# Prompt softmax attention: the forget bias added by VectorE with the maximum, and two heads' key scores in a row

## Chip, cores, metric

The kernel runs on one core of a Trainium2 chip. The metric is the device time of one execution, in microseconds. It works in fp32 throughout. TensorE is PE in the rows (its weight loads PEld), VectorE is DVE, ScalarE is ACT, GpSimd is POOL, SyncE is SP.

## The reference, cut to what matters

Two layers of a decoder trunk run on a prompt of 512 tokens and on 8 sample sequences of 4 tokens. Each layer has a mixer of three branches, their merge, and an expert stage. The change touches one branch, "forgetting attention" over the prompt: 8 heads of 64, causal softmax attention, to whose scores a cumulated log-forget term is added.

```python
def _fox_attend(q, Fq, pos_q, k, v, Fk, pos_k):
    s = jnp.einsum("bthd,bshd->bhts", q, k) * (HB_DIM ** -0.5)
    s = s + (Fq[..., :, None] - Fk[..., None, :])
    s = jnp.where(pos_k[None, :] <= pos_q[:, None], s, -jnp.inf)
    p = jax.nn.softmax(s, axis=-1)
    return jnp.einsum("bhts,bshd->bthd", p, v)
```

F is the running sum of log-sigmoid gates, one per head and token. The term Fq is the same for all keys of a query, so the softmax does not depend on it; only -Fk has to be added.

## The kernel before

Everything is feature-major: q and k of the prompt lie as 4 slots of 128 partitions (`QBs`, `KBs`), two heads of 64 in each, the even head on partitions 0 to 63 and the odd one on 64 to 127. PSUM is `PS`, 8 banks of 512 fp32 columns. Each engine has its own program; they are ordered by counting semaphores (`Sig`), and the order of work is written out by hand, with no planner. A layer (a loop of two passes) does: conditioning, input projection, recurrent branch, conv and delta-net branch with the gate products woven in, head norms, then prompt attention (lines 901 to 969 on TensorE), sample attention, merge, output, experts.

Prompt attention of a layer: the values are first turned token-major (L907, copied by ScalarE through its helper at L1787). Then 32 items j follow, query block i = j // 8 (128 queries, (i + 1) x 128 keys) and head h = j % 8:

- `fox_scores(j)` on TensorE, three products into one of the banks 0, 1, 7: q by k over 64 rows (L919), the causal mask of the diagonal block as identity by `neg` over 128 rows (L920), and minus the forget row of head h, as a broadcast column over 16 rows (L921). It waits until the exp of item j - 3 has read the bank.
- `fox_max(j)` on VectorE: the negated maximum of the row (L1518), into one of 3 columns of `nmx`.
- exp on ScalarE with that bias and a summed output, into W[5] or W[6] (L1921). It waits for the maximum and for the turn of item j - 2 (L1920).
- `fox_probs_t(j)` on TensorE: i + 1 transposes of 128 columns (L930); VectorE copies them to W[7] or W[8] (L1541).
- `fox_out(j)` on TensorE: the turned probabilities by the values, i + 1 products of 64 columns (L941).

An fp32 product is two matmul instructions in the trace; a transpose is one. TensorE's order for item j is: turn j, scores j + 3, values j - 1. After all heads of a block VectorE scales the output by the reciprocal sums (`fox_scale`, L1528), TensorE turns it (`fox_out_t`, L952, after the item with h = 2 of the next block), and ScalarE copies it over `QBs` (L1917), ahead of the exp of the item with h = 4 (L1915). VectorE takes the maxima two items ahead of its copies.

Of the kernel before, what the change touches and what calls it, by code (L numbers as in the profile page):

```python
# [19 lines left out]
ALU = mybir.AluOpType  # L20
ACT = mybir.ActivationFunctionType
# [3 lines left out]
AX = mybir.AxisListType  # L25

P = 128
# [3 lines left out]
TP, NSEQ, TS = 512, 8, 4  # L31
# [5 lines left out]
HB = 8  # L37
# [7 lines left out]
LOWEST = -3.0e38  # L45
# [119 lines left out]
def build(nc, a, o):  # L165
    sb = lambda name, shape, dt=F32: nc.alloc_sbuf_tensor(name, shape, dt)
    AR = sb("arena", [P, NAR])
    xT = sb("xT", [P, DC, T])
    hflat = sb("hT", [P, DC * T])
# [4 lines left out]
    ident = sb("ident", [P, P])  # L174
# [11 lines left out]
    PS = nc.alloc_psum_tensor("PS", [P, 8, 512], F32)  # L186
# [46 lines left out]
    OHI = [AR[:, C_OH + 1024 + 512 * i:C_OH + 1024 + 512 * (i + 1)].rearrange("p (t j) -> p t j", t=4) for i in range(2)]  # L233
    EGL = RO[:, 2, 400:448].rearrange("p (h n) -> p h n", h=H)
    CT = RO[:, 1, 0:400].rearrange("p (n k r) -> p n k r", n=5, k=5)
    nmx = sb("nmx", [P, 3])
    RC = sb("RC", [P, 4])
    rtmp = sb("rtmp", [P, TSA])
    CO = RO[:, 2, 0:324].rearrange("p (n t) -> p n t", n=12)
    iota16 = iota[:, 0:16]  # L240
    NTS = [(i * P, P) for i in range(NT)] + [(TP, TSA)]

    init_ld, init_v, init_c = (nc.alloc_semaphore(n) for n in ("init_loads", "init_bounds", "init_silu"))
# [44 lines left out]
    fv_mm, fv_cp = Sig("fox_vtok_mm", 5), Sig("fox_vtok_ready", 5)  # L288
    fs_mm, fs_nm, fs_ex = Sig("fox_scores_mm", 32), Sig("fox_max_ready", 32), Sig("fox_probs_ready", 32)
    fp_mm, fp_cp, fo_mm = Sig("fox_probs_t_mm", 32), Sig("fox_probs_t_ready", 32), Sig("fox_out_mm", 32)  # L290
    fn_r, ft_mm, ft_cp = Sig("fox_out_scaled", 4), Sig("fox_out_t_mm", 4), Sig("fox_out_t_ready", 4)
    fx_r = Sig("fox_qk_ready", 1)
    pt_ld = Sig("page_table_loaded", 16)
# [245 lines left out]
    def _(pe):  # L539
        mm = nc.tensor.matmul  # L540
        tr = nc.tensor.transpose
# [43 lines left out]
        with pe.Fori(0, L) as l:  # L585
# [15 lines left out]
            for m in range(48):  # L601
                i = tr(PS[:, 7, m * 9:(m + 1) * 9], MT[:, m * P:(m + 1) * P], ident[0:9, 0:9])
# [43 lines left out]
            for n, (lv, p) in enumerate(blocks):  # L646
# [7 lines left out]
                for h in range(H):  # L654
                    i = mm(PS[0:w, 4 + n % 4, h * w:(h + 1) * w], Ks[:, h, c0:c0 + w], Qs[:, h, c0:c0 + w], start=True, stop=True)
# [8 lines left out]
            for p in range(5):  # L664
# [11 lines left out]
                if p < NT:  # L676
# [3 lines left out]
                    for h in range(H):  # L680
# [4 lines left out]
                        i = mm(PS[:, 6 + p % 2, hs], kt[:, hs], vt[:, hs], start=True, stop=True)  # L685
# [223 lines left out]
            pe.wait_ge(fv_cp.sem, fv_cp.at(l, 5))  # L909
            pe.nop(nofuse=True)  # L910

            def fox_scores(j):
                i, h = j // HB, j % HB
                hp, N = slice(64 * (h % 2), 64 * (h % 2) + 64), (i + 1) * P
                if j >= 3:
                    pe.wait_ge(fs_ex.sem, fs_ex.at(l, j - 2))
                    pe.nop(nofuse=True)
                b = (0, 1, 7)[j % 3]
                mm(PS[:, b, 0:N], QBs[hp, h // 2, i * P:(i + 1) * P], KBs[hp, h // 2, 0:N], start=True, stop=False)  # L919
                mm(PS[:, b, i * P:N], ident[:, :], cn("neg"), start=False, stop=False, skip_group_check=True)  # L920
                mm(PS[:, b, 0:N], cn("nsel")[0:16, h:h + 1].to_broadcast([16, P]), R_F[:, 0:N], start=False, stop=True).then_inc(fs_mm.sem, 1)  # L921

            def fox_probs_t(j):
                pe.wait_ge(fs_ex.sem, fs_ex.at(l, j + 1))
                pe.nop(nofuse=True)
                if j >= 2:
                    pe.wait_ge(fp_cp.sem, fp_cp.at(l, j - 1))
                    pe.nop(nofuse=True)
                for k in range(j // HB + 1):
                    t_ = tr(PS[:, 2 + j % 2, k * P:(k + 1) * P], W[5 + j % 2][:, k * P:(k + 1) * P], ident[:, :])  # L930
                t_.then_inc(fp_mm.sem, 1)

            def fox_out(j):
                i, h = j // HB, j % HB
                pe.wait_ge(fp_cp.sem, fp_cp.at(l, j + 1))
                pe.nop(nofuse=True)
                if h == 0 and i >= 2:
                    pe.wait_ge(fn_r.sem, fn_r.at(l, i - 1))
                    pe.nop(nofuse=True)
                for k in range(i + 1):  # L940
                    t_ = mm(PS[:, 4 + i % 2, h * 64:(h + 1) * 64], W[7 + j % 2][:, k * P:(k + 1) * P], W[k][:, h * 64:(h + 1) * 64],  # L941
                            start=(k == 0), stop=(k == i))
                t_.then_inc(fo_mm.sem, 1)

            def fox_out_t(i):
                pe.wait_ge(fn_r.sem, fn_r.at(l, i + 1))
                pe.nop(nofuse=True)
                if i:
                    pe.wait_ge(ft_cp.sem, ft_cp.at(l, i))
                    pe.nop(nofuse=True)  # L950
                for c in range(4):
                    t_ = tr(PS[:, 6, c * P:(c + 1) * P], W[10][:, c * P:(c + 1) * P], ident[:, :])  # L952
                t_.then_inc(ft_mm.sem, 1)

            for j in range(3):
                fox_scores(j)
            for j in range(4 * HB):
                fox_probs_t(j)
                if j + 3 < 4 * HB:
                    fox_scores(j + 3)  # L960
                if j:
                    fox_out(j - 1)
                if j >= HB and j % HB == 2:
                    fox_out_t(j // HB - 1)
            fox_out(4 * HB - 1)
            fox_out_t(3)

            pe.wait_ge(ft_cp.sem, ft_cp.at(l, 4))
# [174 lines left out]
    def _(v):  # L1143
# [94 lines left out]
        with v.Fori(0, L) as l:  # L1238
# [275 lines left out]
            def fox_max(j):  # L1514
                v.wait_ge(fs_mm.sem, fs_mm.at(l, j + 1))
                v.nop(nofuse=True)
                N = (j // HB + 1) * P
                NV.tensor_reduce(nmx[:, j % 3:j % 3 + 1], PS[:, (0, 1, 7)[j % 3], 0:N], AX.X, ALU.max, negate=True).then_inc(fs_nm.sem, 1)  # L1518

            def fox_scale(i):  # L1520
                v.wait_ge(fo_mm.sem, fo_mm.at(l, HB * (i + 1)))
                v.nop(nofuse=True)
                if i:
                    v.wait_ge(ft_mm.sem, ft_mm.at(l, i))
                    v.nop(nofuse=True)
                NV.reciprocal(rs8[:, i % 2, :], rs8[:, i % 2, :])
                v.drain()
                tt(W[10].rearrange("p (h d) -> p h d", h=HB), PS[:, 4 + i % 2, :].rearrange("p (h d) -> p h d", h=HB),  # L1528
                   bc(rs8[:, i % 2, :].unsqueeze(2), [P, HB, 64]), ALU.mult).then_inc(fn_r.sem, 1)

            fox_max(0)
            fox_max(1)
            for j in range(4 * HB):
                if j + 2 < 4 * HB:
                    fox_max(j + 2)
                v.wait_ge(fp_mm.sem, fp_mm.at(l, j + 1))
                v.nop(nofuse=True)
                if j >= 2:
                    v.wait_ge(fo_mm.sem, fo_mm.at(l, j - 1))
                    v.nop(nofuse=True)  # L1540
                cp(W[7 + j % 2][:, 0:(j // HB + 1) * P], PS[:, 2 + j % 2, 0:(j // HB + 1) * P]).then_inc(fp_cp.sem, 1)  # L1541
                if j and j % HB == 0:
                    fox_scale(j // HB - 1)
            fox_scale(3)

            QBD = wide(2, 1024).rearrange("p (q c m) -> p q c m", q=NSEQ, c=4)
# [238 lines left out]
    def _(s_):  # L1785
# [29 lines left out]
        with s_.Fori(0, L) as l:  # L1815
# [93 lines left out]
            for p in range(5):  # L1909
                w = NTS[p][1]  # L1910
                s_.wait_ge(fv_mm.sem, fv_mm.at(l, p + 1))
                copy(W[p][0:w, :], PS[0:w, p % 2, :]).then_inc(fv_cp.sem, 1)
            for j in range(4 * HB):
                i, h = j // HB, j % HB
                if h == 4 and i:  # L1915
                    s_.wait_ge(ft_mm.sem, ft_mm.at(l, i))
                    copy(QBs[:, :, (i - 1) * P:i * P], PS[:, 6, :].rearrange("p (c t) -> p c t", c=4)).then_inc(ft_cp.sem, 1)  # L1917
                s_.wait_ge(fs_nm.sem, fs_nm.at(l, j + 1))
                if j >= 2:
                    s_.wait_ge(fp_mm.sem, fp_mm.at(l, j - 1))  # L1920
                act(W[5 + j % 2][:, 0:(i + 1) * P], PS[:, (0, 1, 7)[j % 3], 0:(i + 1) * P], ACT.Exp, bias=nmx[:, j % 3:j % 3 + 1],  # L1921
                    accum_out=rs8[:, i % 2, h:h + 1]).then_inc(fs_ex.sem, 1)
            s_.wait_ge(ft_mm.sem, ft_mm.at(l, 4))
            copy(QBs[:, :, 3 * P:4 * P], PS[:, 6, :].rearrange("p (c t) -> p c t", c=4)).then_inc(ft_cp.sem, 1)

            def seq_exp(q):
                s_.wait_ge(qs_nm.sem, qs_nm.at(l, q + 1))
# [184 lines left out]
```

## Time and profile before

| | us |
|---|---|
| runs (3), median | 6506.03 (6500.93 to 6507.33) |
| profiled execution, time | 6507.38 |
| profiled execution, span from first to last instruction | 6505.8 |
| TensorE busy in the span | 6083.6 |
| VectorE, ScalarE, GpSimd busy | 2342.1, 806.2, 1318.6 |
| prompt attention, layer 0, from the first score product to the last turn | 168.4 |
| the same, layer 1 | 170.6 |

All times in rows are of the one profiled execution. A busy TensorE is not TensorE at its peak: the granted clock stands beside it (1.00 is 2.4 GHz, 0.50 is 1.2 GHz), and the ends of matmuls are modelled, so the distance between starts is the safer figure.

### The profile page before, as it was taken

The page shows a single profiled execution, that of the slowest core. Times are in us where ns is not written, and L with a number is a line of the kernel's source. Part 1 is how long each engine was busy: PE and PEld are TensorE (multiplying, and loading weights), DVE is VectorE, ACT ScalarE, POOL GpSimd, SP SyncE. Part 2 cuts the span into 40 slices and gives each one's busy share as a digit, 9 for nine tenths or more (in the row PEclk, how much of TensorE's full clock was granted, in tenths as well). Part 3 has the DMA queues.
Part 4 walks back from the last instruction along what each step waited for, and adds up shares of the span by engine and source line. Part 5 has one row for each costly group of instructions (what it writes and reads, how often), then busy time and mean ns, then how long its engine had stood idle before and what let it go on. Part 6 is the DMA issues. An engine that isn't in the chain of part 4 may idle for free.

```text
span 6505.8 us, 82022 instructions
## 1 busy us (share of the span) xinstructions
PE 6083.6 (94%) x27548; PEld 4735.0 (73%) x27548; DVE 2342.1 (36%) x5128; ACT 806.2 (12%) x1476; POOL 1318.6 (20%) x1553
## 2 busy tenths in 40 slices
PE   6998887999899999999979978879999999999998
PEld 3886675527778888888848856755377788888887
DVE  1114233212195325554401142322122943255543
ACT  1101111101112321100011011111011123111000
POOL 0000000120000047775200000011100000477752
PEclk9998896599999999999999988955999999999999
DMA  6882111063144449999769721110531544499996
GB/s 231 259 246 71 47 40 57 18 192 109 52 161 160 142 150 349 342 345 346 290 216 267 230 70 45 43 67 23 170 109 55 172 159 139 169 350 342 349 347 258
DMA packets 642536, 1168.83 MB, mean 180 GB/s; under 512 B 61072, under 2 KB 402064, under 8 KB 641248
## 3 DMA queue, kind: packets, MB, share of 16 engines
q1 hardware_dynamic: 510080, 760.84, 35.4%
q0 software_dynamic: 132192, 404.84, 17.5%
q8 instruction: 120, 1.97, 0.1%
q14 instruction: 144, 1.18, 0.1%
HBM read 1097.87 MB, written 201.82 MB: 200 GB/s over the span
## 4 chain that ended last, share of the span: by engine, by line
PE 90%; DVE 4%; DMA 2%; DVEq 2%; issue 1%; ACT 1%; SPq 0%; ACTq 0%; POOL 0%; POOLq 0%
PE PS L1081 29%; PE PS L1114 14%; PE PS L549 12%; PE PS L625 4%; PE PS L1036 3%; PE PS L743 2%; PE PS L984 2%; PE PS L1057 2%; PE PS L1055 2%; PE PS L1017 2%; PE PS L1100 2%; DMA ring<-in_wst 1%; PE PS L581 1%; PE PS L595 1%; PE PS L921 1%
## 5 line engine op out<-in xcount | busy, mean ns | idle before, releaser
L1081 PE MATMUL PS<-hT,ring 128*128 128x288 f32 (+1 forms) x8192 | 1902.8, 393 | 5.1 <-ACT arena L1787 5.1
L1081 PEld LDWEIGHTS PS<-hT,ring 128*128 128x128 f32 x8192 | 1551.6, 191 | 310.7 <-issue 5.5
L1114 PE MATMUL PS<-arena,ring 128*128 128x256 f32 x4096 | 884.9, 379 | 3.3 <-DVE arena L1743 3.3
L1114 PEld LDWEIGHTS PS<-arena,ring 128*128 128x128 f32 x4096 | 779.3, 190 | 108.3 <-issue 4.1
L1787 ACT ACTIVATE arena<-PS 128x512 f32<-128x512 f32 (+9 forms) x538 | 333.2, 629 | 2752.2 <-DVEq L1775 661.0
L549 PE MATMUL PS<-hT,ring 128*128 128x272 f32 x2816 | 658.1, 393 | 0.0
L549 PEld LDWEIGHTS PS<-hT,ring 128*128 128x128 f32 x2816 | 530.5, 190 | 104.8 <-issue 0.9
L514 POOL DMA_INDIRECT arena<-gelu_rows,hT x512 | 493.1, 963 | 164.5 <-issue 139.7
L625 PE MATMUL PS<-hT,ring 128*128 128x272 f32 x1536 | 411.6, 418 | 35.5 <-ACT arena L1787 35.5
L1634 DVE SCALAR_TENSOR_TENSOR PS<-arena,PS 128x1024 f32<-128x1024 f32 x282 | 363.0, 1287 | 217.9 <-DMA arena<-v_rows,RO 207.3
L1634 DVE SCALAR_TENSOR_TENSOR PS<-hT,arena,PS 128x1024 f32<-128x1024 f32 x288 | 370.6, 1287 | 182.7 <-DMA hT<-v_rows,RO 176.2
L505 POOL DMA_DIRECT2D gelu_rows<-arena x64 | 48.3, 754 | 1762.3 <-ACTq L1970 1691.2
L625 PEld LDWEIGHTS PS<-hT,ring 128*128 128x128 f32 x1536 | 299.8, 204 | 105.9 <-issue 48.8
L528 POOL DMA_INDIRECT hT<-v_rows,RO x288 | 271.1, 941 | 283.2 <-DVE PS L1634 207.2
L528 POOL DMA_INDIRECT arena<-v_rows,RO x288 | 271.5, 943 | 169.7 <-issue 88.4
L1720 DVE TENSOR_SCALAR arena<-iota,RO 128x128 f32<-128x128 f32 x512 | 150.1, 293 | 406.5 <-PE PS L1100 350.7
L1743 DVE TENSOR_TENSOR arena<-arena 128x256 f32<-128x256 f32 x256 | 108.7, 425 | 383.5 <-ACT arena L1996 382.8
L456 POOL DMA_DIRECT2D out_hg_p<-arena x2 | 1.1, 549 | 1037.7 <-DVEq L1304 1037.7
L595 PE MATMUL PS<-ring,cT 128*9 128x256 f32 x672 | 158.2, 388 | 53.8 <-DMA ring<-in_wst 30.8
L1968 ACT ACTIVATE arena<-PS 128x288 f32<-128x288 f32 x256 | 105.0, 410 | 766.5 <-PE PS L1081 766.5
L743 PE MATMUL PS<-arena 128*128 128x128 f32 (+1 forms) x1360 | 156.4, 270 | 41.8 <-DVE arena L1460 27.5
L1996 ACT ACTIVATE arena<-PS 128x256 f32<-128x256 f32 x256 | 98.1, 383 | 784.7 <-PE PS L1081 784.7
(360 smaller groups left out, 5824.8 us busy)
## 6 DMA issues: line engine op xcount, KB each, us to landing
ring<-in_uv SPq DMA_DIRECT2D x768, 512.0 KB, 5.4
ring<-in_wst SPq DMA_DIRECT2D x312, 512.0 KB, 3.6
v_rows<-in_uv SPq DMA_DIRECT2D x256, 512.0 KB, 6.2
gelu_rows<-arena POOLq DMA_DIRECT2D x64, 576.0 KB, 4.1
arena<-in_ck SPq DMA_DIRECT2D x128, 256.0 KB, 3.5
arena<-in_cvv POOLq DMA_DIRECT2D x128, 256.0 KB, 3.3
gate_tiles<-arena SPq DMA_DIRECT2D x96, 136.0 KB, 1.8
arena<-gate_tiles SPq DMA_DIRECT2D x48, 272.0 KB, 4.1
```

The source lines that it names most:

```text
L514: g.indirect_dma_start(DOT[:, GCOL[blk] + k:GCOL[blk] + k + 1], None, gelus, bass.IndirectOffsetOnAxis(ap=EIX[blk][:, k:k + 1].bitcast(U32 ...
L528: g.indirect_dma_start(ROW[n % 4], None, vrows, bass.IndirectOffsetOnAxis(ap=IDX[:, GCOL[blk] + k:GCOL[blk] + k + 1], axis=0)).then_inc(ro ...
L549: i = mm(dst[:, hf, :], w[:, c, :], src[:, c, hf * HT:(hf + 1) * HT], start=(c == 0), stop=(c == DC - 1))
L595: mm(PS[0:9, b, 0:2 * P], cT[:, c, :], ring[:, 2 * b:2 * b + 2, c, :], start=(c == 0), stop=False)
L625: i = mm(PS[:, 2 + hf, 0:HT], ring[:, n % 4, c, :], hT[:, c, hf * HT:(hf + 1) * HT], start=(c == 0), stop=(c == DC - 1))
L743: i = mm(PS[0:w, bank, ho], lhs[0:w, ho], rhs[0:w, ho], start=True, stop=True)
L1036: i = mm(PS[:, 2 * (m % 4) + hf, 0:HT], ring[:, ys % 4, (4 if st == 1 else 0) + c, :], src[:, c, hf * HT:(hf + 1) * HT], start=(c == 0), s ...
L1081: i = mm(PS[:, 2 + s % 2, 0:n], ring[:, s, c, :], src[:, c, :], start=(c == 0), stop=(c == DC - 1))
L1114: i = mm(PS[:, 2 + b, 0:TD], ring[:, s, j, :], WB[:, row, :], start=(row == 0), stop=(row == NK - 1))
L1634: i = stt(htk(blk), buf, act_, htk(blk), ALU.mult, ALU.add)
L1720: ts(OHJ[b][:, j, :], iota[:, :], ROd[:, 1, t_:t_ + 1], None, ALU.is_equal)
L1787: copy = lambda out, in_: act(out, in_, ACT.Copy)
```

## The change

The forget bias of each head is spread once per layer over 128 partitions: 8 products of 16 rows by 512 columns, copied by ScalarE into `BF[h]`, which lies where the normed input was. Inside the items the 16-row product is gone; VectorE's pass for the maximum now adds `BF[h]`, negates, writes the sum back over the scores in PSUM, and takes the minimum; exp reads with scale -1. Scores are made for two heads (t = j // 2) in a row into the banks (0, 1) or (6, 7): both q by k products, then both masks. TensorE's order for pair t is: turn both, scores of pair t + 2, values of both heads of pair t - 1. The turned probabilities have four buffers in place of two, `nmx` four columns in place of three. The turn of a block's output goes into its own output bank (4 or 5) in place of bank 6, and stands at the end of the pass of a block's pair 0 in place of the pass of head 2; ScalarE's copy of it stays ahead of the exp of head 4.

```diff
+    BF = [hflat[:, TP * h:TP * (h + 1)] for h in range(HB)]
+    FS = ((0, 1), (6, 7))
+    FPT = [W[7], W[8], W[11], W[12]]
...
+            for h in range(HB):
+                if h >= 4:
+                    pe.wait_ge(bf_cp.sem, bf_cp.at(l, h - 3))
+                    pe.nop(nofuse=True)
+                mm(PS[:, FS[h // 2 % 2][h % 2], 0:TP], cn("nsel")[0:16, h:h + 1].to_broadcast([16, P]), R_F[:, 0:TP],
+                   start=True, stop=True).then_inc(bf_mm.sem, 1)
+
+            def fox_scores(t):
+                i, c = t // 4, t % 4
+                N = (i + 1) * P
+                if t < 2:
+                    pe.wait_ge(bf_cp.sem, bf_cp.at(l, 6 + 2 * t))
+                else:
+                    pe.wait_ge(fs_ex.sem, fs_ex.at(l, 2 * t - 2))
+                pe.nop(nofuse=True)
+                for e in range(2):
+                    hp = slice(64 * e, 64 * e + 64)
+                    mm(PS[:, FS[t % 2][e], 0:N], QBs[hp, c, i * P:N], KBs[hp, c, 0:N], start=True, stop=True)
+                for e in range(2):
+                    mm(PS[:, FS[t % 2][e], i * P:N], ident[:, :], cn("neg"), start=False, stop=True, skip_group_check=True).then_inc(fs_mm.sem, 1)
...
-                mm(PS[:, b, 0:N], cn("nsel")[0:16, h:h + 1].to_broadcast([16, P]), R_F[:, 0:N], start=False, stop=True).then_inc(fs_mm.sem, 1)
...
             def fox_out_t(i):
                 pe.wait_ge(fn_r.sem, fn_r.at(l, i + 1))
                 pe.nop(nofuse=True)
-                if i:
-                    pe.wait_ge(ft_cp.sem, ft_cp.at(l, i))
-                    pe.nop(nofuse=True)
                 for c in range(4):
-                    t_ = tr(PS[:, 6, c * P:(c + 1) * P], W[10][:, c * P:(c + 1) * P], ident[:, :])
+                    t_ = tr(PS[:, 4 + i % 2, c * P:(c + 1) * P], W[10][:, c * P:(c + 1) * P], ident[:, :])
                 t_.then_inc(ft_mm.sem, 1)
...
+            fox_scores(0)
+            fox_scores(1)
+            for t in range(16):
+                fox_probs_t(2 * t)
+                fox_probs_t(2 * t + 1)
+                if t + 2 < 16:
+                    fox_scores(t + 2)
+                if t:
+                    fox_out(2 * t - 2)
+                    fox_out(2 * t - 1)
+                if t > 4 and t % 4 == 1:
+                    fox_out_t(t // 4 - 1)
+            fox_out(30)
+            fox_out(31)
             fox_out_t(3)
...
-                NV.tensor_reduce(nmx[:, j % 3:j % 3 + 1], PS[:, (0, 1, 7)[j % 3], 0:N], AX.X, ALU.max, negate=True).then_inc(fs_nm.sem, 1)
+                score = PS[:, FS[j // 2 % 2][j % 2], 0:N]
+                NV.tensor_tensor_reduce(score, score, BF[h][:, 0:N], -1.0, -LOWEST, ALU.add, ALU.min, nmx[:, j % 4:j % 4 + 1]).then_inc(fs_nm.sem, 1)
...
+            for t in range(16):
+                if t + 1 < 16:
+                    fox_max(2 * t + 2)
+                    fox_max(2 * t + 3)
+                fox_turned(2 * t)
+                fox_turned(2 * t + 1)
+                if t and t % 4 == 0:
+                    fox_scale(t // 4 - 1)
             fox_scale(3)
...
+            for h in range(HB):
+                s_.wait_ge(bf_mm.sem, bf_mm.at(l, h + 1))
+                copy(BF[h], PS[:, FS[h // 2 % 2][h % 2], 0:TP]).then_inc(bf_cp.sem, 1)
```

## Rows read from the trace of the kernel before

**Rows 1.** The page: its first part (busy us of each engine), its fourth (the chain).
```profile
PE 6083.6 (94%) x27548; PEld 4735.0 (73%) x27548; DVE 2342.1 (36%) x5128; ACT 806.2 (12%) x1476; POOL 1318.6 (20%) x1553
...
PE 90%; DVE 4%; DMA 2%; DVEq 2%; issue 1%; ACT 1%; SPq 0%; ACTq 0%; POOL 0%; POOLq 0%
```

The columns of a row of sums are: stretch, its length, busy us (and instructions) of PE, PEld, DVE, ACT and POOL, the granted clock of TensorE, the DMA share, GB/s.

**Rows 2.** Sums over stretches: the stage in layer 0 and in layer 1.
```profile
1130.88:1299.30 168.42, 166.83 (x448) 95.88 (x448) 35.66 (x75) 22.06 (x69) 34.50 (x69) 0.52 0.10 27
4363.86:4534.50 170.64, 168.59 (x448) 97.52 (x448) 36.23 (x78) 22.66 (x69) 34.80 (x69) 0.51 0.09 26
```

**Rows 3.** Order of time, one item at 512 keys: start, duration, engine, line.
```profile
1263.66 1.78 PEld L941 LDWEIGHTS PS<-arena 128*128 128x128 f32 x8 [1.50 <-issue]
...
1265.22 0.87 PEld L930 LDWEIGHTS PS<-ident,arena 128*128 128x128 f32 x4
...
1266.42 0.50 PEld L919 LDWEIGHTS PS<-arena 64*128 64x128 f32 x2 [0.33 <-issue]
...
1268.42 0.50 PEld L920 LDWEIGHTS PS<-arena,ident 128*128 128x128 f32 x2 [1.50 <-issue]
...
1269.14 0.50 PEld L921 LDWEIGHTS PS<-arena 16*128 16x128 f32 x2 [0.22 <-issue]
...
1271.14 1.78 PEld L941 LDWEIGHTS PS<-arena 128*128 128x128 f32 x8 [1.50 <-issue]
```

**Rows 4.** Order of time, the bias product at 128 keys and what follows it.
```profile
1145.32 0.50 PEld L921 LDWEIGHTS PS<-arena 16*128 16x128 f32 x2 [0.22 <-issue]
...
1146.04 0.50 PEld L941 LDWEIGHTS PS<-arena 128*128 128x128 f32 x2 [0.22 <-issue]
```

**Rows 5.** Order of time in the tail of the stage, without score products.
```profile
1289.36 1.83 PEld L941 LDWEIGHTS PS<-arena 128*128 128x128 f32 x8
...
1290.96 0.87 PEld L930 LDWEIGHTS PS<-ident,arena 128*128 128x128 f32 x4
...
1295.67 0.97 PEld L941 LDWEIGHTS PS<-arena 128*128 128x128 f32 x8 [0.27 <-issue]
```

**Rows 6.** Order of time in the head norm before the stage: 20-row products.
```profile
1106.87 14.71 PE L581 MATMUL PS<-arena 20*128 20x272 f32 x32
```

**Rows 7.** Sums over stretches: norm products, value turns, stage start, stage, tail.
```profile
1118.00:1120.00 2.00, 2.00 (x5) 1.39 (x5) 0.91 (x2) 0.00 (x0) 0.00 (x0) 0.50 0.00 0
1126.00:1130.00 4.00, 4.00 (x19) 2.75 (x17) 0.00 (x0) 2.40 (x4) 1.01 (x2) 0.50 1.02 355
...
1130.80:1134.10 3.30, 3.22 (x16) 2.36 (x16) 0.58 (x2) 1.95 (x4) 1.03 (x3) 1.00 0.81 232
1134.20:1294.50 160.30, 160.30 (x414) 90.93 (x414) 32.36 (x67) 20.09 (x65) 33.37 (x67) 0.50 0.09 23
1294.70:1297.90 3.20, 1.92 (x16) 1.67 (x15) 1.56 (x3) 0.00 (x0) 0.00 (x0) 1.00 0.00 0
```

**Rows 8.** Order of time: the first two score groups of the stage.
```profile
1130.85 0.29 PEld L919 LDWEIGHTS PS<-arena 64*128 64x128 f32 x2 [1.22 <-issue]
...
1132.09 0.29 PEld L919 LDWEIGHTS PS<-arena 64*128 64x128 f32 x2
```

**Rows 9.** Order of time: a block's output turned, its copy, then head 4's exp.
```profile
1272.91 1.06 PE L952 MATMUL PS<-ident,arena 128*128 128x128 f32 x4
...
1274.01 0.60 ACT L1787 ACTIVATE arena<-PS 128x512 f32<-128x512 f32 x1 [13.30 <-PE PS L952]
1274.50 0.68 ACT L1921 ACTIVATE arena<-PS,nmx 128x512 f32<-128x512 f32 x1
...
1275.07 0.20 ACT L1921 ACTIVATION_READ_ACCUMULATOR arena<-PS,nmx 128x1 f32 x1
```

**Rows 10.** Groups by line and form in the stage: the maximum over 512 keys.
```profile
L1518 DVE TENSOR_REDUCE nmx<-PS 128x1 f32<-128x512 f32 x8 | 5.5, 690 | 27.5 <-PE PS L921 27.5
```

**Rows 11.** The page's fifth part: VectorE adding to PSUM in place.
```profile
L1634 DVE SCALAR_TENSOR_TENSOR PS<-arena,PS 128x1024 f32<-128x1024 f32 x282 | 363.0, 1287 | 217.9 <-DMA arena<-v_rows,RO 207.3
```

**Rows 12.** Waits in the stage: who waited for whom, total, times, longest.
```profile
DVE nmx L1518 <- PE PS L921: 85.9, 29, 7.2
```

More of the change, by code:

```diff
@@ L235, in build @@
     CT = RO[:, 1, 0:400].rearrange("p (n k r) -> p n k r", n=5, k=5)
-    nmx = sb("nmx", [P, 3])
+    nmx = sb("nmx", [P, 4])
     RC = sb("RC", [P, 4])
@@ L290, in build @@
     fp_mm, fp_cp, fo_mm = Sig("fox_probs_t_mm", 32), Sig("fox_probs_t_ready", 32), Sig("fox_out_mm", 32)
+    bf_mm, bf_cp = Sig("fox_forget_spread", HB), Sig("fox_forget_ready", HB)
     fn_r, ft_mm, ft_cp = Sig("fox_out_scaled", 4), Sig("fox_out_t_mm", 4), Sig("fox_out_t_ready", 4)
@@ L910, in _ @@
             pe.nop(nofuse=True)
[L912 to L916, printed above, removed]
-                    pe.nop(nofuse=True)
-                b = (0, 1, 7)[j % 3]
-                mm(PS[:, b, 0:N], QBs[hp, h // 2, i * P:(i + 1) * P], KBs[hp, h // 2, 0:N], start=True, stop=False)
-                mm(PS[:, b, i * P:N], ident[:, :], cn("neg"), start=False, stop=False, skip_group_check=True)
-                mm(PS[:, b, 0:N], cn("nsel")[0:16, h:h + 1].to_broadcast([16, P]), R_F[:, 0:N], start=False, stop=True).then_inc(fs_mm.sem, 1)
+            for h in range(HB):
+                if h >= 4:
+                    pe.wait_ge(bf_cp.sem, bf_cp.at(l, h - 3))
+                    pe.nop(nofuse=True)
+                mm(PS[:, FS[h // 2 % 2][h % 2], 0:TP], cn("nsel")[0:16, h:h + 1].to_broadcast([16, P]), R_F[:, 0:TP],
[13 more added lines that the diff above has]
+                    mm(PS[:, FS[t % 2][e], i * P:N], ident[:, :], cn("neg"), start=False, stop=True, skip_group_check=True).then_inc(fs_mm.sem, 1)
             def fox_probs_t(j):
@@ L937, in fox_out @@
                 if h == 0 and i >= 2:
-                    pe.wait_ge(fn_r.sem, fn_r.at(l, i - 1))
+                    pe.wait_ge(ft_cp.sem, ft_cp.at(l, i - 1))
                     pe.nop(nofuse=True)
                 for k in range(i + 1):
-                    t_ = mm(PS[:, 4 + i % 2, h * 64:(h + 1) * 64], W[7 + j % 2][:, k * P:(k + 1) * P], W[k][:, h * 64:(h + 1) * 64],
+                    t_ = mm(PS[:, 4 + i % 2, h * 64:(h + 1) * 64], FPT[j % 4][:, k * P:(k + 1) * P], W[k][:, h * 64:(h + 1) * 64],
                             start=(k == 0), stop=(k == i))
@@ L947, in fox_out_t @@
                 pe.nop(nofuse=True)
-                if i:
-                    pe.wait_ge(ft_cp.sem, ft_cp.at(l, i))
-                    pe.nop(nofuse=True)
                 for c in range(4):
-                    t_ = tr(PS[:, 6, c * P:(c + 1) * P], W[10][:, c * P:(c + 1) * P], ident[:, :])
+                    t_ = tr(PS[:, 4 + i % 2, c * P:(c + 1) * P], W[10][:, c * P:(c + 1) * P], ident[:, :])
                 t_.then_inc(ft_mm.sem, 1)
[L955 to L965, printed above, removed]
+            fox_scores(0)
[12 more added lines that the diff above has]
+            fox_out(31)
             fox_out_t(3)
@@ L1516, in fox_max @@
                 v.nop(nofuse=True)
-                N = (j // HB + 1) * P
-                NV.tensor_reduce(nmx[:, j % 3:j % 3 + 1], PS[:, (0, 1, 7)[j % 3], 0:N], AX.X, ALU.max, negate=True).then_inc(fs_nm.sem, 1)
+                N, h = (j // HB + 1) * P, j % HB
+                score = PS[:, FS[j // 2 % 2][j % 2], 0:N]
+                NV.tensor_tensor_reduce(score, score, BF[h][:, 0:N], -1.0, -LOWEST, ALU.add, ALU.min, nmx[:, j % 4:j % 4 + 1]).then_inc(fs_nm.sem, 1)
             def fox_scale(i):
@@ L1529, in fox_scale, with fox_turned @@
                    bc(rs8[:, i % 2, :].unsqueeze(2), [P, HB, 64]), ALU.mult).then_inc(fn_r.sem, 1)
+            def fox_turned(j):
+                v.wait_ge(fp_mm.sem, fp_mm.at(l, j + 1))
+                v.nop(nofuse=True)
+                if j >= 4:
+                    v.wait_ge(fo_mm.sem, fo_mm.at(l, j - 3))
+                    v.nop(nofuse=True)
+                cp(FPT[j % 4][:, 0:(j // HB + 1) * P], PS[:, 2 + j % 2, 0:(j // HB + 1) * P]).then_inc(fp_cp.sem, 1)
+            v.wait_ge(bf_cp.sem, bf_cp.at(l, HB))
+            v.nop(nofuse=True)
             fox_max(0)
             fox_max(1)
[L1533 to L1543, printed above, removed]
+            for t in range(16):
[6 more added lines that the diff above has]
+                    fox_scale(t // 4 - 1)
             fox_scale(3)
@@ L1916, in _ @@
                     s_.wait_ge(ft_mm.sem, ft_mm.at(l, i))
-                    copy(QBs[:, :, (i - 1) * P:i * P], PS[:, 6, :].rearrange("p (c t) -> p c t", c=4)).then_inc(ft_cp.sem, 1)
+                    copy(QBs[:, :, (i - 1) * P:i * P], PS[:, 4 + (i - 1) % 2, :].rearrange("p (c t) -> p c t", c=4)).then_inc(ft_cp.sem, 1)
                 s_.wait_ge(fs_nm.sem, fs_nm.at(l, j + 1))
@@ L1920, in _ @@
                     s_.wait_ge(fp_mm.sem, fp_mm.at(l, j - 1))
-                act(W[5 + j % 2][:, 0:(i + 1) * P], PS[:, (0, 1, 7)[j % 3], 0:(i + 1) * P], ACT.Exp, bias=nmx[:, j % 3:j % 3 + 1],
+                act(W[5 + j % 2][:, 0:(i + 1) * P], PS[:, FS[j // 2 % 2][j % 2], 0:(i + 1) * P], ACT.Exp, bias=nmx[:, j % 4:j % 4 + 1], scale=-1.0,
                     accum_out=rs8[:, i % 2, h:h + 1]).then_inc(fs_ex.sem, 1)
             s_.wait_ge(ft_mm.sem, ft_mm.at(l, 4))
-            copy(QBs[:, :, 3 * P:4 * P], PS[:, 6, :].rearrange("p (c t) -> p c t", c=4)).then_inc(ft_cp.sem, 1)
+            copy(QBs[:, :, 3 * P:4 * P], PS[:, 5, :].rearrange("p (c t) -> p c t", c=4)).then_inc(ft_cp.sem, 1)
             def seq_exp(q):
```

## Prediction

> **What bounds the kernel now.** I read the page first [rows 1]: TensorE is busy for 94% of the span and carries 90% of the chain that ended last. Then I summed the engines over the stage that the change touches, prompt softmax attention, once in each layer [rows 2]: 168.4 us in layer 0 and 170.6 us in layer 1, 339 us of the span. In it TensorE is idle for 1.6 us, the other engines are free most of the time (VectorE 36 us, ScalarE 22 us of 168), and TensorE works at 0.5 of its full clock (0.52 in the mean), that is at 1.2 GHz. So what counts in this stage is TensorE's own time at the lower clock, and then the waits that the new order makes. The third view is the order of time of one head at 512 keys [rows 3], where the start of one group of weight loads to the start of the next gives the price: weighted values of one head (L941, 8 instructions) 1.56 us, turning the probabilities (L930, 4) 1.20, scores (L919, 2) 2.00, mask (L920, 2) 0.72, forget bias (L921, 2) 2.00; together 7.48 us. At 128 keys [rows 4] the bias takes 0.72 us. Between 128 and 512 columns it grows by 1.28 us, so 0.427 us per 128 columns for the two instructions and 0.29 us that do not depend on the columns. I read these 0.29 us as the cost of going from one height of the array (16, 64 or 128 rows) to another: in the tail of the stage, where only 128-row work is left, four turns take 0.87 us instead of 1.20 and eight value products 1.60 us [rows 5], with nothing lost between them.
>
> **The change, per layer, at the lower clock.**
>
> (1) L921 goes: per head 0.72, 1.15, 1.57 and 2.00 us in the four query blocks, 5.44 us for eight heads each: 43.5 us less.
>
> (2) Fewer changes of height. For two heads there were eight changes; without L921's own (in (1)) they cost 2 x 0.33 before L919, 2 x 0.29 after it, and 2 x 0.29 after L920. Now a pair has one change to 64 rows (0.33) and one back (0.29). The saving is 0.33 + 0.29 + 0.58 = 1.2 us a pair, 16 pairs: 19.5 us. The lower bound: if going from the lower to the upper 64 rows costs 0.29 us like any other change, 0.29 x 16 = 4.7 us of this are lost.
>
> (3) Two heads' scores in a row, on different halves of the rows and into different banks. No row shows two such products side by side, so the bounds are these: nothing overlaps, 0; or the second head is wholly hidden behind the first, 17 us (2 instructions x 0.213 us per 128 columns x 10 x 4 pairs). I take the middle: the first head's two instructions come one after the other, so the second head's first can at best run beside the first head's second, one of four hidden, 8.5 us less.
> The Trainium skill (TensorEngine Tiling (Array Packing), Key Properties) says both things that matter here: a change of tiling mode drains the array, which agrees with the 0.29 us, and different row tiles of one mode run in parallel, which nothing in this trace shows; by that rule the term is 8.5 us or more, without it 0.
>
> (4) Eight spreads of the bias, 16 rows x 512 columns, stand ahead of the scores. Low products of one height follow each other without loss (32 instructions of 272 columns in 14.71 us, 0.46 each [rows 6], which is 0.427 us per 128 columns and pair again), so a spread takes 1.71 us at the lower clock and half at the higher. The stage begins at the higher clock for 3.3 us [rows 7]: four spreads in 3.4 us, four in 6.8, 10.3 us more. The first score groups had that stretch before: 1.24 us a head [rows 8] against 0.72 x 3 = 2.16, some 2.5 us over it, which they now lose. Together 12.8 us more. ScalarE's copies (0.60 us each, as L1787 in [rows 9]) are shorter than a low-clock spread and are hidden; the last one ends about 0.75 us after the last spread, behind the first pair's scores (about 2 us).
>
> (5) VectorE: the maximum over 512 keys takes 0.69 us [rows 10], and the nearest pass that adds to PSUM in place takes 1.287 us for 1024 columns [rows 11], so some 0.64 us for 512. I take 0.69. A pair then costs VectorE two maxima and two copies, 4 x 0.69 = 2.8 us against 9 us of TensorE: hidden, cost 0. Uncovered, it would matter from 4 us an operation on. ScalarE has 2 x (0.68 + 0.20) = 1.8 us for a pair [rows 9], also hidden: exp of head j waits for its maximum, which VectorE takes a pair ahead, and for the turn of head j-2 (the wait at L1920), after which TensorE still has a whole pair of scores and values, 3 us or more, before it asks.
>
> (6) One wait is new. In query blocks 1 to 3 ScalarE's copy of the turned output comes between the exp of heads 3 and 4 (L1915). TensorE turns that output at the end of the pass of pair 0, and the very next thing it wants is head 4's exp. Before, a whole head lay between. In [rows 9] the turn (L952) starts at 1272.91 and is done about 0.85 later, the copy starts at 1274.01 and head 4's accumulator read ends at 1275.27: 1.5 us, plus some 0.15 us to wake TensorE, three times: 5.0 us more. Nothing else is late through it: the second exp hides behind the first turn. SP issues nothing that hangs on these steps; POOL's loads of the value pages wait for the stage's last copy and move with it.
>
> Sum: 43.5 + 19.5 + 8.5 - 12.8 - 5.0 = 53.7 us a layer, 107 us in two. The profiled execution took 6507.4 us (span 6505.8 and 1.6 around it), 1.4 above the median of the runs; the sum gives 6400.0 for it and 6399 against the median, and I say 6400 us. As a check, a pair at 512 keys goes from 14.96 us to 1.74 + 0.33 + 2.56 + 0.29 + 0.85 + 3.20 = 9.0 us, one at 128 keys from 6.0 to 3.3.
>
> **The clock** is the open size. It was low while 20-row products kept TensorE 100% busy, and rose after twenty 128-row turns and after the last score group, when only L930 and L941 were left [rows 7]. In a head at 512 keys 128-row work (0.85 + 1.56 + 0.43) is 38% of 7.48 us; in the new pair it is (1.7 + 3.2 + 0.85) of 9.0, 64%, and two overlapping 64-row products would fill the array too. So the clock may rise inside the long blocks. At the higher level eight value products take 0.97 us [rows 5], 0.12 each; a pair at 512 keys would be 28 such instructions (3.4 us), three score instructions of 0.427 and two changes of 0.2 ([rows 8]: 1.24 / 3 less 0.213), about 5.1 us, 4 us less, 16 us less in block 3 of a layer and some 13 in block 2. Early blocks, with more of the time in changes of height, I expect to stay low, and the spreads, all low products, make sure that the stage starts low.
> The Trainium skill (TensorE: Matmul & The Clock Gate, Part 4) holds that the full clock does not engage for transposes; the trace speaks against it, for the clock rose right after twenty of them. By the page a rise would be less likely than I put it.
>
> **The rivals.** (A) No overlap of the two heads, and perhaps a loss between them: 43.5 + 19.5 - 12.8 - 5.0 = 45.2, or 40.5 us a layer: 6416 to 6425 us. For it: no row shows any overlap on TensorE. Chance 0.33. (B) Overlap, and the clock high for block 3 or more: 107 + 32 = 139 us for block 3 and 165 with block 2, 6367 us down to 6341. Chance 0.20. (C) The other side: the exp of a pair is not ready when TensorE asks, at every pair. The new order has two pairs of banks where it had three single banks, so it waits for two maxima and two exps at once: at 512 keys 2 x 0.69 + 2 x 0.88 + three hand-overs of 0.2 = 3.7 us, wholly uncovered, at 128 keys some 2.3 by the slope of 0.133 us per 128 columns in each of the four passes. That is 3.0 us x 16 = 48 us a layer and leaves 6 us a layer: about 6495 us; from 3.4 us a pair on it turns slower. Against it: in [rows 12] the maxima wait 86 us of the stage for TensorE's products, TensorE has no such wait in [rows 2], and the maxima are still taken a pair ahead. Chance 0.04, with 0.02 of slower. That the bias pass is so dear as to bound the stage needs ten times 0.69 us to be slower; it is in these 0.02. My own forecast, overlap of a quarter with at most a short rise of the clock, 6380 to 6410: 0.43.
>
> **Numbers.** 6400 us. From (B)'s likelier part at 6362 to (A)'s end with a little over, 6430, the range leaves out the deeper half of (B), 0.10, and (C), 0.04, and a few hundredths for what I have not seen. A time within 0.2% (13 us) of before is what a measurement can't tell from no change: faster 0.95, same 0.03, slower 0.02.
>
> **What would show it.** No line like L921 within the pairs; a stage of about 115 us; pairs at 512 keys 9 us apart; starts of the two score products closer than 1.7 us if they overlap, at 1.7 if not; TensorE idle for about 1.7 us three times a layer, waiting for the exp after the copy; maxima of 0.7 us; the clock 0.5 except at both ends. Wrong would be: waits of TensorE for exp at every pair, maxima of several us, or a clock of 1.0 through the last blocks, which would put the time near 6350.

## The result, and the profile after

The changed kernel took 6330.8 us (median of 8 runs, 6325.3 to 6336.6) against 6502.1 for the kernel before (8 runs): ratio 0.9736, 95% interval 0.9726 to 0.9747. It is 171 us faster, where I had forecast 107 (6400 us, 6362 to 6430): the sign was right, the time is below the range. The profiled execution has a span of 6329.2 us against 6505.8, 176.6 less.

The page of the changed kernel, its first part and its chain, beside [rows 1]:

```profile
PE 5895.3 (93%) x27452; PEld 4642.0 (73%) x27452; DVE 2339.3 (37%) x5192; ACT 814.3 (13%) x1492; POOL 1318.4 (21%) x1553
...
PE 87%; DVE 4%; issue 3%; DMA 2%; DVEq 2%; ACT 1%; POOLq 1%; POOL 1%; SPq 0%; ACTq 0%
```

The stage in both layers, from the first spread to the last turn of the output, in sums (columns as in [rows 2]):

```profile
1131.85:1211.99 80.14, 74.37 (x400) 53.06 (x400) 33.96 (x105) 25.87 (x76) 34.50 (x69) 0.79 0.21 57
4278.80:4359.01 80.21, 74.42 (x400) 53.11 (x400) 33.96 (x105) 25.86 (x76) 33.79 (x67) 0.79 0.20 56
```

It went from 168.4 and 170.0 us (by the same bounds; the 170.6 of [rows 2] reach a little further) to 80.1 and 80.2: 178 us less, so all of the gain is in the stage, and some 1.5 us were given back behind it. TensorE still fills 93% of the stage. What I had not put in the sum is the eighth column: the granted clock has a mean of 0.79, not 0.5. In stretches, layer 0 of the changed kernel:

```profile
1131.85:1145.70 13.85, 13.85 (x16) 5.11 (x16) 0.00 (x0) 4.18 (x7) 5.64 (x12) 0.50 0.69 198
1145.76:1153.00 7.24, 7.24 (x35) 5.56 (x35) 2.83 (x16) 4.35 (x14) 3.29 (x7) 0.55 0.74 202
1153.00:1166.00 13.00, 11.61 (x86) 8.50 (x85) 7.91 (x32) 5.41 (x22) 5.50 (x11) 1.00 0.03 5
1166.00:1172.00 6.00, 6.00 (x26) 4.59 (x25) 2.38 (x7) 1.34 (x4) 2.71 (x6) 0.50 0.03 6
1173.00:1200.00 27.00, 23.96 (x174) 17.98 (x173) 15.80 (x40) 9.03 (x26) 11.53 (x24) 1.00 0.03 5
1200.00:1206.50 6.50, 6.46 (x33) 6.47 (x32) 2.25 (x4) 1.56 (x4) 2.97 (x6) 0.50 0.02 4
```

The spreads (16 rows high) run at 1.2 GHz, the first pairs too; 6.4 us after the first pair starts, TensorE has 2.4 GHz, and it keeps it but for two stretches of some 6 us, each behind a gap of about 1.5 us in TensorE's work (a third such gap, at 1180 us, has none behind it). Weight loads of two pairs at 512 keys in the changed kernel, to be held against [rows 3]:

```profile
1188.94 0.92 PEld L944 LDWEIGHTS PS<-ident,arena 128*128 128x128 f32 x8
1190.02 0.30 PEld L933 LDWEIGHTS PS<-arena 64*128 64x128 f32 x4 [0.17 <-issue]
1191.08 0.52 PEld L935 LDWEIGHTS PS<-arena,ident 128*128 128x128 f32 x4 [0.76 <-issue]
1191.52 1.42 PEld L955 LDWEIGHTS PS<-arena 128*128 128x128 f32 x12
1192.81 0.92 PEld L944 LDWEIGHTS PS<-ident,arena 128*128 128x128 f32 x8
1193.89 0.30 PEld L933 LDWEIGHTS PS<-arena 64*128 64x128 f32 x4 [0.17 <-issue]
1194.95 0.52 PEld L935 LDWEIGHTS PS<-arena,ident 128*128 128x128 f32 x4 [0.76 <-issue]
1195.39 1.87 PEld L955 LDWEIGHTS PS<-arena 128*128 128x128 f32 x16
1197.12 0.48 PEld L963 LDWEIGHTS PS<-ident,arena 128*128 128x128 f32 x4
```

The first takes 3.87 us, but its values (L955, 12 instructions) are still those of a pair at 384 keys. The second, with 16, is complete: 4.31 us from 1192.81 to 1197.12, where two heads took 14.96. The first pair's four score instructions start at 1190.02 and the masks at 1191.08: 1.06 us, which is 2 x 0.427 and one change of height of 0.2. Four would be 1.71. So the second head costs nothing. The same at the lower clock, in the first pair of the stage (order of time): four instructions of 128 columns in 0.73 us, where two of the same width (the bias product of [rows 4]) took 0.72.

```profile
1145.76 0.50 PEld L933 LDWEIGHTS PS<-arena 64*128 64x128 f32 x4 [1.50 <-issue]
...
1146.49 0.93 PEld L935 LDWEIGHTS PS<-arena,ident 128*128 128x128 f32 x4 [0.22 <-issue]
```

VectorE's new pass, by form, and what TensorE waited for in the stage:

```profile
L1533 DVE CUSTOM_DVE_ANT_0 PS<-PS,hT 128x512 f32<-128x512 f32 x8 | 5.4, 714 | 1.6 <-PE PS L935 1.6
L1533 DVE DVE_READ_ACCUMULATOR2_ANT nmx<- 128x1 f32 x32 | 4.6, 142 | 0.0
```

```profile
PE PS L944 <- ACT arena L1946: 4.3, 3, 1.6
PE PS L963 <- DVE arena L1543: 1.3, 1, 1.3
PE PS L920 <- ACT arena L1809: 0.8, 1, 0.8
```

VectorE's pass over 512 keys takes 0.71 us, and 0.14 to read the result: close to the 0.69 I took. The only waits inside the loop are the three behind ScalarE's copy, 4.3 us in all.

### The profile page after: what moved, and what is told of

It reads as the page before. It is cut to its first block, busy times and chain, and to the rows that moved or that the text cites. A ratio compares the mean times of both kernels' runs of the same rounds, so it can differ in the third digit from the quotient of the medians.

```text
span 6329.2 us, 81896 instructions
## 1 busy us (share of the span) xinstructions
PE 5895.3 (93%) x27452; PEld 4642.0 (73%) x27452; DVE 2339.3 (37%) x5192; ACT 814.3 (13%) x1492; POOL 1318.4 (21%) x1553
## 4 chain that ended last, share of the span: by engine, by line
PE 87%; DVE 4%; issue 3%; DMA 2%; DVEq 2%; ACT 1%; POOLq 1%; POOL 1%; SPq 0%; ACTq 0%
PE PS L1095 30%; PE PS L1128 14%; PE PS L553 12%; PE PS L629 4%; PE PS L1050 3%; PE PS L747 2%; PE PS L998 2%; PE PS L1071 2%; PE PS L1069 2%; PE PS L1114 2%; PE PS L1031 2%; DMA ring<-in_wst 1%; PE PS L585 1%; PE PS L599 1%; PE PS L659 1%
```

## The experiments

The runs were timed in three groups, each beside the kernel before, which took 6502 to 6507 us (medians) in them; the ratio is to the kernel before of the same group. Theory 1: the two score products run wholly side by side, and the clock rises because the low 16-row products have left the loop and the array is fuller. Theory 2: the overlap is not real, and what shortens the stage is only the missing work and a clock that follows how busy TensorE is.

**Overlap taken away, by order.** Score and mask of the even head, then of the odd one:

```diff
                 for e in range(2):
                     hp = slice(64 * e, 64 * e + 64)
                     mm(PS[:, FS[t % 2][e], 0:N], QBs[hp, c, i * P:N], KBs[hp, c, 0:N], start=True, stop=True)
-                for e in range(2):
                     mm(PS[:, FS[t % 2][e], i * P:N], ident[:, :], cn("neg"), start=False, stop=True, skip_group_check=True).then_inc(fs_mm.sem, 1)
```

> The changed kernel with the products of a pair in the order score and mask of the even head, then score and mask of the odd head. Theory 1 (side by side, the second head's score product is hidden wholly; apart it is not): per layer 0.107 us x 2 instructions x 10 x 4 pairs = 8.5 us at the higher clock and two more changes of height of 0.2 us in 16 pairs = 6.4 us, 15 us a layer, 6361 us if the clock stays as it is; about 6430 us if the clock also falls back to 0.5 for the stage. Theory 2 (no overlap, the gain is the clock and the missing bias product alone): only the changes of height, 6344 us.

6438.1 us, ratio 0.9895 (0.9879 to 0.9912). The stage takes 140.4 us in both layers, all of it at the lower clock:

```profile
1142.50:1268.90 126.40, 120.72 (x384) 82.69 (x384) 36.28 (x106) 22.00 (x70) 28.89 (x58) 0.50 0.05 14
```

A mere change of order loses over 100 of the 171 us (107 by the medians). By its own rows this run prices the clock: taking off the lost overlap (17.1 us at this clock) and two changes of height a pair (0.29 x 2 x 16 = 9.3) leaves 114 us for the changed kernel's work at 1.2 GHz, an estimate; it took 80.1. So of the 88.3 us gained in layer 0, about 54 are work and waits, and 34 are the clock.

**Overlap taken away, by place.** Both products on the lower 64 rows (the odd head is computed from the even head's q and k):

```diff
-                    hp = slice(64 * e, 64 * e + 64)
+                    hp = slice(0, 64)
                     mm(PS[:, FS[t % 2][e], 0:N], QBs[hp, c, i * P:N], KBs[hp, c, 0:N], start=True, stop=True)
```

> The changed kernel with both score products of a pair on the lower 64 rows (the odd head is computed from the even head's q and k). Same instructions, same height, same banks, so only the meeting of two row halves is gone. Theory 1: four score instructions of a pair take 2.13 us in place of 1.06 at 512 keys; 8.5 us a layer, 6348 us, more if the clock falls in some blocks. Theory 2: 6331 us, no difference, four instructions in 1.06 us as now.

6408.2 us, ratio 0.9846 (0.9821 to 0.9871); stages of 124.4 and 117.4 us at a mean clock of 0.53 and 0.58. Weight loads of one pair's scores at 512 keys:

```profile
1236.24 0.50 PEld L933 LDWEIGHTS PS<-arena 64*128 64x128 f32 x2 [0.33 <-issue]
1237.26 0.33 PEld L933 LDWEIGHTS PS<-arena 64*128 64x128 f32 x1 [0.52 <-issue]
1238.11 0.33 PEld L933 LDWEIGHTS PS<-arena 64*128 64x128 f32 x1 [0.52 <-issue]
1239.95 0.92 PEld L935 LDWEIGHTS PS<-arena,ident 128*128 128x128 f32 x4 [1.50 <-issue]
```

Four instructions take 3.71 us, 4 x 0.853 and one change of height. In the changed kernel all four weight loads stand together and four instructions take the time of two. The changes of height are the same in both kernels. The overlap is shown, and it is whole: theory 2 falls. The Trainium skill (TensorEngine Tiling (Array Packing), Key Properties) says that different tiles execute in parallel; by that rule the trace agrees. The time lost, 77 us, is over four times the 8.5 us a layer that the overlap is worth at the higher clock: the array is emptier without it, and the clock stays low.

**The bias back on TensorE, in pairs.** Two 16-row products after the masks, a plain maximum, no spreads:

```diff
+                for e in range(2):
+                    mm(PS[:, FS[t % 2][e], 0:N], cn("nsel")[0:16, 2 * c + e:2 * c + e + 1].to_broadcast([16, P]), R_F[:, 0:N], start=False, stop=True).then_inc(fs_mm.sem, 1)
...
-                NV.tensor_tensor_reduce(score, score, BF[h][:, 0:N], -1.0, -LOWEST, ALU.add, ALU.min, nmx[:, j % 4:j % 4 + 1]).then_inc(fs_nm.sem, 1)
+                NV.tensor_reduce(nmx[:, j % 4:j % 4 + 1], PS[:, FS[j // 2 % 2][j % 2], 0:N], AX.X, ALU.max, negate=True).then_inc(fs_nm.sem, 1)
```

> The pair order kept, the bias back on TensorE: two 16-row products after the masks of each pair, a plain maximum on VectorE, no spreads ahead. Theory 1 with the clock held down by low products: the stage stays at 0.5 and takes about 168 - 17 (overlap) - 19.5 (changes of height) + 5 (the new wait) = 137 us, 6440 us. Rival (the pair order alone lets the clock rise): the 16-row products cost 0.427 us x (i + 1) a pair and two changes of 0.2, 23 us less the 14 us of spreads, about 89 us a stage, 6349 us.

6371.3 us, 6358.5 to 6402.5 in its runs, ratio 0.9809 (0.9777 to 0.9842). Neither forecast fits: the clock goes up and down several times in the stage (102.3 us, mean 0.75). So the pair order alone gives about 135 of the 171 us by the medians (between 103 and 145 by the interval). The same order with its bias over 128 rows, in the last experiment, had a mean of 0.99, but there the waits behind ScalarE's copy were gone too, so what the low products alone cost the clock is not shown. The runs here differ by 44 us.

**The kernel before, with nothing but a fuller array.** Its bias product over all 128 rows, 112 of them with zero weights; columns, instructions and order as before:

```diff
-                mm(PS[:, b, 0:N], cn("nsel")[0:16, h:h + 1].to_broadcast([16, P]), R_F[:, 0:N], start=False, stop=True).then_inc(fs_mm.sem, 1)
+                mm(PS[:, b, 0:N], cn("nsel")[:, h:h + 1].to_broadcast([P, P]), R_F128[:, 0:N], start=False, stop=True).then_inc(fs_mm.sem, 1)
```

> The kernel before with one edit: its bias product over all 128 rows (112 rows of zero weights) in place of 16, same columns and result. Theory 1 (the clock follows how much of the array's rows the products use): the stage runs at 1.00, about 90 us in place of 168, 6345 us. Rival (the clock follows only how busy TensorE is, and it was busy all the time): clock stays 0.5 and only two changes of height a head go, 0.58 x 32 = 18.6 us a layer, 6465 us.

6345.5 us, ratio 0.9784 (0.9737 to 0.9831). The stage in sums, both layers, against [rows 2]:

```profile
1133.20:1216.10 82.90, 81.33 (x448) 55.71 (x448) 34.87 (x73) 22.02 (x68) 34.50 (x69) 1.00 0.20 54
4283.30:4366.30 83.00, 81.40 (x448) 55.73 (x448) 34.93 (x73) 22.06 (x68) 34.80 (x69) 1.00 0.20 54
```

The same 448 instructions, but at 1.00 from end to end. Before, TensorE was as busy (166.8 of 168.4 us) and had 0.52. So the clock did not follow how long TensorE was busy. A rival is left by this run: the padding also takes away two of the four changes of height of each head, and the clock might follow the pauses at these changes. The spreads settle it, for they follow each other without a change of height. Over 16 rows they raised the clock in none of the runs; where it was up when they began, it fell while TensorE was busy without a gap. Two stretches of them in layer 1 of a later run (the copy later, below):

```profile
4281.50:4283.00 1.50, 1.50 (x5) 0.61 (x4) 0.00 (x0) 0.98 (x3) 0.60 (x2) 1.00 0.67 193
4284.50:4291.00 6.50, 6.50 (x10) 2.32 (x10) 0.00 (x0) 2.07 (x5) 2.84 (x7) 0.50 0.68 196
```

Over 128 rows (the run on the spreads, below) they begin at the lower clock at 1132.55 and are at the higher from 1136.0 on:

```profile
1136.00:1139.00 3.00, 3.00 (x8) 1.33 (x7) 0.00 (x0) 1.99 (x4) 1.24 (x3) 1.00 0.73 214
```

With equal columns, equal changes and a full TensorE, the clock here followed how many of the array's rows the products used. The padding is also the cheapest form of most of the gain (162 us by the medians, between 110 and 171 by the interval), if not a safe one: one of its four runs took 6402.4 us, with a mean clock of 0.938 over the execution where the fastest had 0.949.

**What is left in the changed kernel.** Four runs with the spreads over 128 rows (`nsel` and the forget row over all partitions, as above), with ScalarE's copy ahead of head 6's exp in place of head 4's (`if h == 6 and i:`), with both, and with VectorE's work increased:

> The changed kernel with the eight spreads over all 128 rows (zero weights below the 16), same columns. The run before showed the clock following the height of the products, so the spreads should take the stage to 1.00 within their first third: 14 us become about 9, and the pairs of the first block start at 1.00, 3 to 4 us less; 9 to 17 us less a layer, 6300 to 6313 us. Rival (the drop at the copy waits decides the clock anyway): only the spreads gain, 5 us a layer, 6321 us.

> The changed kernel with ScalarE's copy of the turned output ahead of head 6's exp in place of head 4's, so that a pair of turns and values lies between. Theory: TensorE's three waits of about 1.5 us go (4.5 us a layer), and with them the two falls of the clock that follow them (two stretches of 6.8 us at 0.5, about 3 us each); 10 us a layer, 6311 us. Rival: the wait moves to head 6 and nothing is gained, 6331 us.

> Both edits, the spreads over 128 rows and the copy ahead of head 6's exp. If they add: 20 to 25 us a layer less than the changed kernel, the whole stage at 1.00 in about 58 us, 6285 us. If the clock falls anyway: about 6305 us.

> The changed kernel with one more pass of VectorE over the scores (a plain maximum whose result is not used) ahead of each forget pass. If VectorE's work is hidden at the changed kernel's pace, as the prediction has it: within 5 us of 6331. If the pass is on the path: up to 0.29 to 0.69 us x 32, 16 us a layer, 6363 us, and the clock may fall with the waits.

| edit | stage in layer 0, 1 (us) | mean clock, layer 0 | median (us) | ratio |
|---|---|---|---|---|
| changed kernel | 80.1, 80.2 | 0.79 | 6330.8 | 0.9736 (0.9726 to 0.9747) |
| spreads 128 rows | 69.8, 70.2 | 0.93 | 6328.6 | 0.9732 (0.9716 to 0.9748) |
| copy later | 68.1, 64.8 | 0.85 | 6327.4 | 0.9727 (0.9711 to 0.9744) |
| both | 59.2, 60.8 | 1.00 | 6324.5 | 0.9725 (0.9709 to 0.9741) |
| maximum pass added | 80.2, 73.4 | 0.79 | 6329.4 | 0.9729 (0.9713 to 0.9746) |

The stages shrank as I had expected, by 10 to 21 us, and the time did not. The first three expectations of the whole time missed. The rival of the second, 6331 us, is near the measured 6327 by its number only: it had the wait move to head 6, and TensorE's waits behind the copy are gone. With them went both falls of the clock, which in layer 0 is at 1.00 from 1153.2 us to the end of the stage, so the falls do hang on these waits. The fourth expectation held: VectorE's added pass costs nothing (its work in the stage went from 34 to 45 us, and the stage of layer 0 stayed; in layer 1 the clock stood higher, 0.86). The run with both edits shows where the gain went, in the stretch behind its stage and in the waits (of TensorE, then of VectorE):

```profile
1191.10:1216.60 25.50, 0.00 (x0) 0.00 (x0) 4.06 (x10) 0.60 (x1) 10.92 (x22) 0.54 0.06 14
```

```profile
PE PS L999 <- DVEq L1580: 25.6, 1, 25.6
DVE arena L1579 <- DMA arena<-in_cl: 21.0, 1, 21.0
```

The running sum over the past log-forget rows (the scan, which sample attention needs) waits for 64 small loads that GpSimd issues, most of them 1.2 us apart, from about the stage's start on. In the kernel before the last was issued at 1210.7, long before the stage ended at 1299; in the changed kernel the scan begins at 1213.91, right when the last one lands. That is the new bound, and the changed kernel stands exactly at it: in layer 1 its scan already waits 1.5 us.

**The bound taken away.** SyncE issues 24 of the 64 loads after its first key pages, on a semaphore of its own:

```diff
+                if q == 2:
+                    for qq in range(5, NSEQ):
+                        for pg in range(NPG):
+                            r = sp.value_load(PTAB[0:1, qq * NPG + pg:qq * NPG + pg + 1], min_val=0, max_val=a["ck"].shape[1] - 1)
+                            sp.dma_start(LG[8 * qq:8 * qq + 8, pg * PAGE:(pg + 1) * PAGE], a["cl"][l, r]).then_inc(lg_l2.sem, 16)
...
-                for pg in range(NPG):
+                for pg in range(NPG if q < 5 else 0):
```

alone, with both edits from above, and with the spreads also moved ahead of the turn of the values:

> The changed kernel with 24 of the 64 loads of the past log-forget rows issued by SyncE after its first key pages, on a semaphore of its own, in place of GpSimd. In the changed kernel the last of these loads lands just as the stage ends, so nothing is yet to be gained: 6331 us, within 5. If the loads already hold up the changed kernel: 5 us or more less.

> Spreads over 128 rows, the copy ahead of head 6's exp, and the split loads. Theory (the gain of the first two was lost in a wait for the past log-forget rows, 25.6 us of TensorE in layer 0): that wait goes and about 21 us a layer come out, 6283 us. Rival (another wait takes its place, the key or value pages): about 6320 us.

> As the run before, with the eight spreads ahead of the turn of the values, right behind the head norms, while VectorE still multiplies the delta-net output (TensorE idle there for 3.8 us). 4 to 6 us a layer less than with the spreads behind: 6273 us. Rival: the spreads only push the value turns back, 6283 us.

Alone 6324.9 us, ratio 0.9718 (0.9701 to 0.9734): 6 us below the changed kernel where I had said within 5, but the intervals overlap, and the rows of the changed kernel had only the scan's wait of 1.5 us to give. With both edits 6284.5, ratio 0.9659 (0.9643 to 0.9675), which is what was expected: 40 us less than the same kernel without the split. Its stage, at the higher clock throughout, and its scan, without a wait:

```profile
1134.00:1193.20 59.20, 57.41 (x400) 43.20 (x400) 33.58 (x105) 25.56 (x76) 22.48 (x45) 1.00 0.29 76
```

```profile
1195.09 2.29 DVE L1587 TENSOR_TENSOR_SCAN arena<-ones,arena 64x1028 f32<-64x1028 f32 x1
```

With the spreads early 6279.7, ratio 0.9653 (0.9637 to 0.9669): perhaps 5 us better, the intervals overlap and do not decide it.

**Is VectorE's bias needed for it?** The same kernel with the bias on TensorE over 128 rows, in pairs (the edit is that of the third experiment, with `nsel` and the forget row over all partitions):

> The pair order with the bias on TensorE over 128 rows (two products after the masks of each pair), a plain maximum on VectorE, the copy ahead of head 6's exp and the split loads; no spreads. The clock should be 1.00 throughout, as with the bias on VectorE; the bias products cost 0.213 us x 10 x 8 heads = 17 us a layer against 7 to 9 us for the spreads: 9 us a layer more than the run with all three edits, about 6300 us. If only the bias on VectorE lets the clock rise: 6370 us or more.

6311.0 us, ratio 0.9702 (0.9685 to 0.9718); stage 69.0 us at 0.99 in layer 0, 71.6 in layer 1. Expected 6300, a little worse. Moving the bias to VectorE is thus worth 10 to 12 us a layer by the stages (13 by the time) once the clock is high: real, but a small part of what it seemed to bring. A little of it in layer 1 is clock, 0.95 there.

## Why the prediction was wrong

(1) **The bias product.** Its price, 43.5 us a layer, holds at the lower clock. At the higher it is little more than half, 23 us by an estimate from the 0.213 us per 128 columns of two instructions and one change of 0.2 us. Against that stand the spreads, so that the product, over 128 rows, costs only 10 to 12 us more than they do.

(2) **Changes of height.** The pair at 512 keys shows the two that I named and no third: L933 to L935 1.06 us, nothing between the two heads. In the run on the lower rows, too, the second head pays none. Right. (The terms as I wrote them give 19.2, not 19.5. Rival (C) has a slip too, 2.3 us at 128 keys where its own slope gives 2.1. Neither matters.)

(3) **Overlap** was mis-sized: I took one instruction of four hidden, 8.5 us a layer, and it is two of four, 17 us at the lower clock. My reason (the second head can start only beside the first head's second instruction) does not hold. Which two instructions meet the rows do not tell.

(4) **Spreads.** I counted on the higher clock for the first 3.3 us, as [rows 7] had it. It was low in both layers of the profiled execution: 13.9 us for the spreads in place of 10.3 (in layer 1 of the run with the copy later it was high for the first 3 us). With them over 128 rows the stage shrinks by 10 us. Of the 8.5 us by which the overlap went beyond my sum the spreads took back 3.6, and the rest the rows do not place. That the work and waits at the lower clock come out about 54 us less, by the estimate from the first experiment, and so equal my sum, is thus luck in part.

(5) **VectorE** is hidden: 0.71 us a pass, and a further pass over every score changes nothing.

(6) **The new wait** came as worked out, three times 1.3 to 1.6 us, 4.3 in all against 5.0. I missed what hangs on it: in two of the three cases the clock was at 0.5 for some 6 us afterwards.

**The clock** is the step that failed: my sum priced all the work at 0.5 and put the rise at nothing. I wrote that it may rise inside the long blocks and expected the early blocks to stay low; it rose in the first block, 6.4 us after the first pair's start. It is worth about 34 us a layer. What I named as a sign of being wrong, a clock of 1.0 through the last blocks and a time near 6350, is in the main what came. I had the mechanism and gave it 0.20, and with an overlap of a quarter its two last blocks came to 6341 us, so even rival (B) ended above the measured 6331. Two signs in the rows were there: the 20-row products that kept TensorE busy all the time at the lower clock, and the tail that rose on 128-row work alone. I counted only 128-row work as filling the array (64%) and gave the overlapping halves a remark; the run with the halves not overlapping shows that they decide it. The Trainium skill (TensorE: Matmul & The Clock Gate, Part 4) holds that the full clock does not engage for transposes. The kernel before speaks against it, more plainly than I had put it. Behind 3.79 us without work TensorE did nothing but the twenty value turns:

```profile
1125.37 4.75 PE L907 MATMUL PS<-ident,arena 128*128 128x128 f32 x20 [3.79 <-DVEq L1511]
```

The clock was 0.50 during them, and the first products behind them, from 1130.88 on, had 1.00 [rows 7]; so it was in layer 1. In both layers of the changed kernel the same twenty turns were followed by 0.50, and no run isolates what makes the difference. In loops in which turns are a good part of the work the clock stayed at 1.00.

Rival (A) falls (the overlap is there). Rival (C) falls (no wait at every pair). Of GpSimd I wrote only that its loads of the value pages move with the stage, and left out its 64 loads of the past log-forget rows. Here that cost 1.5 us, but the next 20 us a layer were already shut off by them.

## What to carry to other kernels

When TensorE is busy all the time and its granted clock is 0.5, look at how many rows of the array its products use before taking work away: padding a 16-row product to 128 rows with zero weights gave about 160 us here by the medians (at least 110), most of what the whole change gave. Put products on different row halves next to each other, since two then cost the time of one, and price an order by its clock as well as by its work. When a stage is halved, look first for loads that were timed by its length: here 64 small ones took over as the bound at once, and only then did two further edits worth 21 us a layer show in the time.

## What the runs showed of the hardware

- Two fp32 products over 64 rows, one on the lower and one on the upper half, into different banks, take the time of one (1.06 us for both at 512 columns and 2.4 GHz, 3.71 us on the same half at 1.2 GHz, of which four times 0.853 are columns).
- Changing the order of four products, or padding one of them, moved the granted clock of a whole stage: 0.79 to 0.50, and 0.52 to 1.00, with TensorE busy over 90% of it in each case. Sixteen instructions of one height in a row, without a gap, did the same: from 1.00 to 0.50 over 16 rows, from 0.50 to 1.00 over 128.
- Of three gaps of about 1.5 us in an otherwise full stage, two were followed by some 6 us at 1.2 GHz; without the gaps there was no fall.
- The runs of the third and fourth experiments scatter by 44 and 64 us, and their mean clock with them (0.944 in the fastest and 0.936 in the slowest of the third, 0.949 and 0.938 in the fourth). Those of the kernel with all three edits, whose stage is at 1.00 in both layers, scatter by 3 us.
- With nothing but transposes in TensorE's last 4.7 us, and no work in the 3.8 us ahead of them, the next products ran at 2.4 GHz (both layers of the kernel before).
